# The last two tiles of each chunk, from the eleventh tile on, as three fp32r products of split operands

### What does this kernel compute?

```python
z = rmsnorm(h, norm_g)
proj = jnp.einsum('btd,de->bte', z, w_in)          # (.., 1024) x (1024, 9216)
a_val, a_glu, a_gate, b_h, b_c, b_b, b_gate, m_a, m_b = jnp.split(proj, SPLIT_IDX, axis=-1)
u_a = a_val * jax.nn.sigmoid(a_glu)
c_a, new_buf_a = causal_dwconv(buf_a, u_a, conv_a_w)             # 31 taps
c_a = layernorm(c_a + conv_a_b.astype(c_a.dtype), ln_a_g, ln_a_b)
y_a = jax.nn.silu(c_a) * jax.nn.silu(a_gate)
u_b = b_c * b_h
c_b, new_buf_b = causal_dwconv(buf_b, u_b, conv_b_w)             # 3 taps
y_b = b_b * c_b * jax.nn.silu(b_gate)
merged = (jax.nn.sigmoid(m_a) * jnp.einsum('btc,cd->btd', y_a, w_pa)
          + jax.nn.sigmoid(m_b) * jnp.einsum('btc,cd->btd', y_b, w_pb))
h = h + jnp.einsum('btd,de->bte', merged, w_out)                 # then a final rmsnorm
```

### What does the change do?

44 of the 96 tiles (the last two of each chunk from tile 10 on) no longer use float32 matmuls. Each operand is written as a high part of type float32r (fp32r) and a low part, the rest. ScalarE copies the weights of such a tile from the ring to `w_high`, and GpSimd subtracts to get `w_low`, five tiles ahead, in six buffers each. The moving operands are split likewise, by ScalarE (`moving_high`) and VectorE (`moving_low`), in halves or pairs of blocks. Each block of such a tile is then three fp32r matmuls (high by high, high by low, low by high), with one column more in front so that the count is even. The number of convolution taps behind some tiles and the place of two ScalarE operations also change. `sig` and `xg` now share their memory with `y_high` and `y_low`.

```diff
+SPLIT = [t for t in range(len(TILES)) if t >= 10 and t % PER >= 2]
+PARTS, AHEAD = 6, 5
...
-        x, xg, z, sq = sb("x", K, TX), sb("xg", K, TZ), sb("z", K, TZ), sb("sq", K, TZ)
+        x, z, sq = sb("x", K, TX), sb("z", K, TZ), sb("sq", K, TZ)
...
-        sig, ua = sb("sig", K, TZ), sb("ua", K, TZ)
+        w_high, w_low = sb_split("w_high", PARTS, K, P), sb_split("w_low", PARTS, K, P)
+        ua = sb("ua", K, TZ)
...
+        z_high, z_low = sb_split("z_high", K, 1 + TZ), sb_split("z_low", K, 1 + TZ)
+
+        with nc.sbuf_tensor("sig", [P, K, TZ], F32) as sig, nc.sbuf_tensor("xg", [P, K, TZ], F32) as xg:
+            pass
+        y_high, y_low = sb_split("y_high", K, 1 + TS), sb_split("y_low", K, 1 + TS)
...
         def psum(t):
-            return bank[t % BANKS][:, 0:width(t)]
+            front = t in SPLIT
+            return bank[t % BANKS][:, front:front + width(t)]
+
+        def raw(t):
+
+            return ring[:, t // 2 % HALVES, t % 2, :, :]
+
+        def part(t):
+            return SPLIT.index(t)
...
-                    sp.wait_ge(tile_done, PER // 2 * (i - HALVES + 1))
+
+                    for t in (2 * (i - HALVES), 2 * (i - HALVES) + 1):
+                        if t in SPLIT:
+                            sp.wait_ge(w_low_ready, part(t) + 1)
+                        else:
+                            sp.wait_ge(tile_done, t + 1)
...
+            for t, (kind, j) in enumerate(TILES):
+                if t + AHEAD in SPLIT:
+                    p = part(t + AHEAD)
+                    pool.wait_ge(w_high_ready, p + 1)
+                    G.tensor_tensor(w_low[:, p % PARTS, :, :], raw(t + AHEAD), w_high[:, p % PARTS, :, :].bitcast(F32), ALU.subtract)\
+                        .then_inc(w_low_ready, 1)
...
+            def high_part(t):
+                p = part(t)
+                wait_loaded(act, t // 2)
+                if p >= PARTS:
+
+                    act.wait_ge(tile_done, SPLIT[p - PARTS] + 1)
+                A.activation(w_high[:, p % PARTS, :, :], raw(t), ACT.Copy).then_inc(w_high_ready, 1)
+
+            def moving_high(name, dst, src, js):
+                n = src.shape[2]
+                A.activation(dst[:, js, dst.shape[2] - n:], src[:, js, :], ACT.Copy).then_inc(high_ready[name], 1)
+
+            def front_columns(*parts):
+                for dst in parts:
+                    A.activation(dst[:, :, 0:1], z[:, :, 0:1], ACT.Copy).then_inc(front_ready, 1)
+
+            act.wait_ge(z_ready, 2)
+            front_columns(z_high, z_low)
+            for half in range(2):
+                moving_high("z", z_high, z, slice(KH * half, KH * (half + 1)))
             for t, (kind, j) in enumerate(TILES):
                 if emptied(t)[0]:
                     empty(t)
+                if t >= PER and t + AHEAD in SPLIT:
+                    high_part(t + AHEAD)
+                if kind == "bb" and j % PER == PER - 1:
+                    wait_emptied(act, t)
+                    if j == PER - 1:
+                        front_columns(y_high, y_low)
+                    moving_high("yb", y_high, yb, slice(j + 1 - PER, j + 1))
+                if (kind, j) in (("agate", PER + 1), ("ma", 0)):
+                    half = kind == "ma"
+                    act.wait_ge(ya_ready, half + 1)
+                    moving_high("ya", y_high, ya, slice(PER * half, PER * (half + 1)))
+                if kind == "pa" and j % 2:
+                    act.wait_ge(merged_ready, j + 1)
+                    moving_high("m", z_high, merged, slice(j - 1, j + 1))
...
-                if (kind, j) == ("mb", K - 1):
+                if (kind, j) == ("pb", 3):
                     act.wait_ge(centered, 1)
                     A.activation(sq[:, :, 0:TS], conv_a[:, :, :], ACT.Square).then_inc(c_squared, 1)
+                if (kind, j) == ("pb", K - 1):
...
+            def moving_low(name, dst, src, high, js, n):
+                dve.wait_ge(high_ready[name], n)
+                first = dst.shape[2] - src.shape[2]
+                V.tensor_tensor(dst[:, js, first:], src[:, js, :], high[:, js, first:].bitcast(F32), ALU.subtract)\
+                    .then_inc(low_ready[name], 1)
...
-                    conv_taps(6 if t < AT["bh", 0] else 5)
+                    conv_taps({"glu": 6, "val": 6, "bh": 5, "bc": 4, "bgate": 5, "bb": 4}.get(kind, 5))
...
+                if (kind, j) == ("val", 0):
+                    for half in range(2):
+                        moving_low("z", z_low, z, z_high, slice(KH * half, KH * (half + 1)), half + 1)
+                if kind == "mb" and j in (1, 3):
+                    moving_low("yb", y_low, yb, y_high, slice(PER * (j // 2), PER * (j // 2 + 1)), j // 2 + 1)
                 if kind == "agate" and j % PER == PER - 1:
                     gate_ya(j // PER)
+                if kind == "ma" and j in (1, 3):
+                    moving_low("ya", y_low, ya, y_high, slice(PER * (j // 2), PER * (j // 2 + 1)), j // 2 + 1)
+                if kind == "pa" and j and j % 2 == 0:
+                    moving_low("m", z_low, merged, z_high, slice(j - 2, j), j // 2)
+                if (kind, j) == ("pa", K - 1):
+                    moving_low("m", z_low, merged, z_high, slice(K - 2, K), K // 2)
...
+                split = t in SPLIT
+                if split:
+                    pe.wait_ge(w_low_ready, part(t) + 1)
+                elif c == 0:
                     pe.wait_ge(first_in[q], 16)
-                elif q % 2 == 0:
+                else:
                     wait_loaded(pe, t // 2)
                 if t >= BANKS:
                     wait_emptied(pe, t - BANKS)
-                src = {"out": merged, "pb": yb, "pa": ya}.get(kind, z if c else xg)
+                name = {"out": "m", "pb": "yb", "pa": "ya"}.get(kind, "z")
+                src = {"m": merged, "yb": yb, "ya": ya}.get(name, z if c else xg)
+                high, low = (z_high, z_low) if name in ("m", "z") else (y_high, y_low)
+                columns = width(t) + split
+                if split:
+                    pe.wait_ge(front_ready, 2 if name == "z" else 4)
                 for k in range(K):
                     if t in (0, PER) and k % KH == 0:
                         pe.wait_ge(z_ready if t else xg_ready, k // KH + 1)
@@ -426,8 +524,17 @@
                         pe.wait_ge(ya_ready, k // PER + 1)
                     if (kind, j) == ("out", 0):
                         pe.wait_ge(merged_ready, k + 1)
-                    last = T.matmul(psum(t), ring[:, t // 2 % HALVES, t % 2, k, :], src[:, k, src.shape[2] - width(t):],
-                                    start=(k == 0), stop=(k == K - 1))
+                    if not split:
+                        last = T.matmul(psum(t), raw(t)[:, k, :], src[:, k, src.shape[2] - width(t):], start=(k == 0), stop=(k == K - 1))
+                        continue
+
+                    blocks = 2 if name == "m" else PER
+                    if k % blocks == 0:
+                        pe.wait_ge(low_ready[name], k // blocks + 1)
+                    products = ((w_high, high), (w_high, low), (w_low, high))
+                    for n, (w, rows) in enumerate(products):
+                        last = T.matmul(bank[t % BANKS][:, 0:columns], w[:, part(t) % PARTS, k, :], rows[:, k, rows.shape[2] - columns:],
+                                        start=(k == 0 and n == 0), stop=(k == K - 1 and n == len(products) - 1))
                 last.then_inc(tile_done, 1)
```

More of the change, by code:

```diff
@@ L10 @@
 F32 = mybir.dt.float32
+F32R = mybir.dt.float32r
 CORES = 8
@@ L63, in sb, with sb_split @@
             return ctx.enter_context(nc.sbuf_tensor(name, [P, *shape], F32))
+        def sb_split(name, *shape):
+            return ctx.enter_context(nc.sbuf_tensor(name, [P, *shape], F32R))
         def sem(name):
             return ctx.enter_context(nc.semaphore(name))
-        x, xg, z, sq = sb("x", K, TX), sb("xg", K, TZ), sb("z", K, TZ), sb("sq", K, TZ)
+        x, z, sq = sb("x", K, TX), sb("z", K, TZ), sb("sq", K, TZ)
         cst = sb("cst", K, CONSTS)
         ring = sb("ring", HALVES, PER // 2, K, P)
-        sig, ua = sb("sig", K, TZ), sb("ua", K, TZ)
+        w_high, w_low = sb_split("w_high", PARTS, K, P), sb_split("w_low", PARTS, K, P)
+        ua = sb("ua", K, TZ)
         bh, ub = sb("bh", K, TB), sb("ub", K, TB)
@@ L110, in program @@
             sem("h_squared"), sem("h_added"), sem("h_summed"), sem("h_root"), sem("h_rinv"), sem("hg_ready"), sem("y_ready"), sem("y_last_ready"))
+        w_high_ready, w_low_ready, front_ready = sem("w_high_ready"), sem("w_low_ready"), sem("front_ready")
+        high_ready, low_ready = ({name: sem(f"{name}_{part}_ready") for name in ("z", "yb", "ya", "m")} for part in ("high", "low"))
         state_ready, state_stored, y_stored = sem("state_ready"), sem("state_stored"), sem("y_stored")
@@ L166, in _ @@
             G.memset(ones[:, :], 1.0 / D).then_inc(pool_const, 1)
[L168 to L183, removed]
+            for t, (kind, j) in enumerate(TILES):
```

(24 more changed lines are left out.)

### What did one profiled run look like?

How to read it: one execution, slowest core, us unless ns; L and a number is a source line. 1 busy time by engine, 2 the same in 40 slices (tenths; PEclk the granted TensorE clock), 3 DMA queues, 4 the chain that set the end, 5 groups by cost and what they waited for, 6 DMA issues and landing times.

```text
span 196.4 us, 3748 instructions; the slowest of 8 cores (194.0 to 196.4 us)
## 1 busy us (share of the span) xinstructions
PE 181.8 (93%) x1546; PEld 181.4 (92%) x1546; DVE 106.5 (54%) x356; ACT 34.4 (18%) x86; POOL 10.8 (6%) x30
## 2 busy tenths in 40 slices
PE   0299999999999999999999999999999999999970
PEld 0299999999999999999999999999999999999970
DVE  0616189579979999999699901444101003231114
ACT  3204101101100311101301110432434121001120
POOL 0000000000000000301200000000000000003342
PEclk9999999999999999999999999999999999999997
DMA  5899999999999999999999988887989897000002
GB/s 147 234 343 307 357 325 330 335 334 332 349 330 354 340 315 344 370 302 317 322 324 320 310 330 290 274 305 279 270 327 282 260 322 254 3 0 3 0 0 108
DMA packets 8080, 52.30 MB, mean 266 GB/s; under 512 B 896, under 2 KB 1152, under 8 KB 2176
## 3 DMA queue, kind: packets, MB, share of 16 engines
q1 hardware_dynamic: 7776, 51.54, 79.4%
q10 hardware_dynamic: 288, 0.53, 0.7%
HBM read 51.27 MB, written 0.79 MB: 265 GB/s over the span
## 4 chain that ended last, share of the span: by engine, by line
PE 92%; DMA 4%; DVE 1%; DVEq 0%; ACT 0%; SPq 0%; issue 0%
PE bank L429 92%; DMA ring<-w_first 4%; PE stat L408 1%; DVE rinv_h L396 0%; DVEq L61 0%; DVE h L400 0%; ACT root_h L244 0%; SPq L144 0%; ACT sq L242 0%; DVE h L343 0%
## 5 line engine op out<-in xcount | busy, mean ns | idle before, releaser
L429 PE MATMUL bank<-z,ring 128*128 128x129 f32 (+2 forms) x1088 | 126.5, 279 | 0.0
L429 PEld LDWEIGHTS bank<-z,ring 128*128 128x128 f32 x1088 | 126.4, 191 | 0.0
L288 DVE SCALAR_TENSOR_TENSOR conv_sum<-ua,cst,conv_sum 128x128 f32<-128x128 f32 x232 | 62.0, 348 | 0.0
L429 PE MATMUL bank<-xg,ring 128*128 128x159 f32 x64 | 11.4, 347 | 8.7 <-DMA ring<-w_first 8.7
L429 PEld LDWEIGHTS bank<-xg,ring 128*128 128x128 f32 x64 | 11.1, 230 | 8.7 <-DMA ring<-w_first 8.7
L429 PE MATMUL bank<-gate_b,ring 128*128 128x129 f32 x128 | 14.8, 275 | 0.0
L339 DVE TENSOR_TENSOR mix_a<-bank,mix_a 128x129 f32<-128x129 f32 x8 | 2.3, 292 | 22.9 <-PE bank L429 22.9
L429 PEld LDWEIGHTS bank<-gate_b,ring 128*128 128x128 f32 x128 | 14.6, 191 | 0.0
L429 PE MATMUL bank<-conv_a,ring 128*128 128x129 f32 x128 | 14.5, 274 | 0.0
L429 PE MATMUL bank<-merged,ring 128*128 128x129 f32 x128 | 14.5, 274 | 0.0
L429 PEld LDWEIGHTS bank<-conv_a,ring 128*128 128x128 f32 x128 | 14.4, 191 | 0.0
(11 more groups left out here) (70 smaller groups left out, 72.6 us busy)
## 6 DMA issues: line engine op xcount, KB each, us to landing
ring<-w_halves SPq DMA_DIRECT2D x46, 1024.0 KB, 10.0
ring<-w_first SPq DMA_DIRECT2D x4, 512.0 KB, 9.5
x<-x_t SPq DMA_DIRECT2D x1, 640.0 KB, 6.0
y_t<-h SPq DMA_DIRECT2D x1, 258.0 KB, 2.1
y_t<-h ACTq DMA_DIRECT2D x1, 258.0 KB, 2.1
state_t<-state ACTq DMA_DIRECT2D x1, 256.0 KB, 8.8
cst<-consts SPq DMA_DIRECT2D x1, 152.0 KB, 13.4
past_s<-past SPq DMA_DIRECT2D x1, 128.0 KB, 20.7
```

The source lines that it names most:

```text
L288: V.scalar_tensor_tensor(out=out, in0=u, scalar=const(j, C_WA + i), in1=acc, op0=ALU.mult, op1=ALU.add).then_inc(conv_step, 1)
L429: last = T.matmul(psum(t), ring[:, t // 2 % HALVES, t % 2, k, :], src[:, k, src.shape[2] - width(t):], start=(k == 0), stop=(k == K - 1))
```

### How long did it take before?

| what | value |
|---|---|
| median time (2 runs) | 198.9 us (198.5 to 199.29) |
| profiled execution, its own time | 198.17 us |
| its span, slowest core | 196.4 us (cores 194.0 to 196.4) |
| TensorE matmul (PE) busy | 181.8 us (93%), 1546 instructions |
| VectorE (DVE) busy | 106.5 us (54%) |
| ScalarE (ACT) busy | 34.4 us (18%) |
| GpSimd (POOL) busy | 10.8 us (6%) |
| DMA moved | 52.30 MB, mean 266 GB/s |
| granted TensorE clock, slowest to fastest core | 0.991 to 0.995 of full speed |

### What did the forecast say?

The prediction took TensorE to bound the kernel where the change acts. Its terms summed as 198.9 - 17.5 + 3 = 184.4 us; it predicted 184.5 us, with a range of 177 to 203 us.

### What happened to the run time?

New time over old: 1.191, so slower.

The changed kernel took 236.78 us (median of 9 runs) against 198.57 us before (median of 8). The ratio is 1.191, with a 95% interval of 1.190 to 1.193: 38.2 us slower. One of the 9 runs, at 277 us, is not in the ratio: in it, as in some runs of the experiments, the cores of one die had a lower granted clock, and only runs without that are compared.

A forecast was written before the change was run, and what follows sets the result against it.

The forecast's parts named there:

- the price of an fp32r matmul: In 352 blocks on TensorE, each fp32r matmul was assumed to make a single pass: 55 to 58 ns, three about 170 ns.
- a gain of 17 to 18 us: Three fp32r matmuls replacing two float32 instructions on TensorE were to remove about 50 ns from each of 352 blocks.
- the time of float32: On TensorE, a float32 instruction of 110.8 ns was read as two passes of 129 columns, 54 ns each at 2.4 GHz.
- The way to the other side: On TensorE, four-byte weight loads make each fp32r matmul 110.8 ns: 39 us added, 238 us; slower by over 2% had chance 0.27.
- TensorE as the limit: TensorE was said to bound the kernel where the change acts: matmuls 92% of the chain, no gap between 80 and 160 us.
- what was to be given back: Time lost again to weight fetching and splitting work on VectorE, ScalarE and GpSimd, put at 3 us in all.
- ScalarE's copy: ScalarE's copy of 1,024 elements was to take 1.07 us and fit twice into four tiles.
- VectorE's subtractions: VectorE, 94% busy between 40 and 80 us, was to get further subtractions of about 0.7 us each.
- GpSimd's: GpSimd's 1,024-element subtraction, least certain, was to take over 2 us; over 3.2 us each, GpSimd would set the pace.
- the 3 us in all: Total allowance for weight fetching and splitting work, added back after the 17.5 us gain on TensorE.

### Why was the prediction wrong?

**The step that failed** was the price of an fp32r matmul. The prediction took a single pass of 130 columns, 55 to 58 ns, as its whole cost, and made of it a gain of 17 to 18 us. It took 111 ns, the same as one of the two instructions of a float32 matmul. That gave each 130-column block three times 111 ns, 332 ns, where float32 had two times 112, 223 ns.

**The main cause, stated outright:** a matmul with its own 128 columns of four-byte weights takes at least 111 ns on TensorE, because the load of those weights takes that long, and a stream of 130 columns (54 ns) is too short to cover it. Float32 pays this twice for a block, and the change three times. With the third product alone left out the kernel took 198.5 us, the time of before (198.56 us); with only the splitting work kept and the float32 matmuls put back it took 200.0 us; with only the weight columns cut from 128 to 96 an fp32r matmul fell from 111 to 85 ns, and with 64 or 32 weight columns to 61 or 62 ns; with the moving columns cut to 32 it stayed at 110 ns; with bfloat16 parts a product took 57 ns and the kernel 184.3 us.

The sum from the two traces: 320 blocks of 130 or 132 columns became longer by 3 x 110.6 - 2 x 111.7 = 108.5 ns each, 34.7 us. The 32 blocks of 160 columns became longer by only 332 - 2 x 137 = 58 ns, 1.9 us, as float32 was dearer there. In the chunks that alternate between the two kinds the float32 instruction rose from 111.7 ns (before, 528 of them in 58.98 us of the chain) to 113.1 ns (32 in 3.62 us), about 0.9 us over some 640 instructions: each first one behind an fp32r matmul starts the next after 160 ns in place of 112. That is 37.5 us of the 38.2 us measured.

**Why the time of float32 misled.** The prediction read 110.8 ns as two passes of 129 columns (107.5 ns at 2.4 GHz) and concluded that one pass would take half. (It divided 40 us by 361 rows, which count also the matmuls that only reach into the stretch, each row being 275 ns long; by the chain it is 111.7 ns.) The step is not wrong by itself: with 64 in place of 128 weight columns a float32 instruction of 129 moving columns still started every 110 ns, so its two passes alone need about that time. But with 32 moving columns it took 111 ns, so its weight load needs as much too. At 129 columns the two limits coincide, and one number cannot show that there are two. Nor could the busy time of the weight loads tell, in the kernel before:

```profile
L429 PEld LDWEIGHTS bank<-z,ring 128*128 128x128 f32 x1088 | 126.4, 191 | 0.0
```

They were as busy as the matmuls (181.4 against 181.8 us), but with bfloat16 parts, where the stream set the pace of 57 ns, the loads were busy without a gap as well (2.50 of 2.50 us in a stretch of such products alone). Only another shape or type told the two limits apart.

**The rule that would have told it** is in the Trainium skill, "TensorE: Matmul & The Clock Gate", section "LDWEIGHTS (loading the stationary operand)": a weight load takes its columns divided by 1.2, in ns. By that rule 128 columns take 107 ns; the trace agrees for four-byte weights at full clock, with 111 ns a matmul, and 26 ns for 32 columns where the rule has 27. The rows of the loads themselves are 81 to 85 ns longer than the rule at every width (192 ns for 128 columns, 108 for 32), and at a granted clock of 0.50 fp32r matmuls of 64 moving columns lay 213 ns apart, so there the measurement decides. Its section "Weight-path perf modes — Fast Weight Load (FWL) and DoubleRow" says that the compiler turns on a faster load for 128 weight columns of a type other than FP32. The trace agrees for bfloat16 (98 against 191 ns for a load), and shows that fp32r stands on the side of FP32 (192 ns).

**What was right.** The way to the other side that the prediction named, weights of four bytes loaded for each matmul at 110.8 ns, 238 us, is what happened (236.8 us); it had a chance of 0.27, and no row of before spoke against it. Its sum charged the 32 blocks of 160 columns like the others, 3.5 us where 1.9 us came. TensorE as the limit was right. Of what was to be given back, ScalarE's copy was sized well (1.07 foreseen, 1.05 us), VectorE's subtractions too (about 0.7 foreseen, 0.69 to 0.81 us), GpSimd's was within its bounds (over 2 us foreseen, 2.38 us), and the 3 us in all were fair: the splitting work without the new matmuls cost 1.5 us. Where products really took 57 ns, as with bfloat16 parts, 320 blocks saved about 2 x 111.7 - 3 x 57 = 52 ns each and the 32 of 160 columns 2 x 137 - 3 x 69 = 67 ns, 18.8 us together, and the kernel gained 14.3 us. So 4.5 us went back, more than the 3 us foreseen. In that run TensorE waited once for 2.3 us on the sum into `merged`, behind two VectorE operations that took 2.08 and 2.35 us beside GpSimd's subtractions, in place of 0.29 and 0.43 us. Some 1.1 us are the pauses at the changes of kind (3.63 / 32 = 113.4 ns for a float32 instruction in place of 111.7, 640 times). The rest was not traced to single causes.

### What carries over to other kernels?

Cost a matmul by the larger of two times, the stream of its moving columns and the load of its stationary columns, with some ns above it (3 to 14 here), and count loads, not only passes: splitting one float32 product into three products with stationary tiles of their own adds loads. Four-byte parts with 128 weight columns need a stream of about 256 columns before a single pass counts; with some 130 tokens, parts of two bytes gained 7%, at coarser arithmetic, where fp32r lost 19%. When one number fits one explanation well, a second limit may lie at the same place: change the shape of one operand in a short run and see whether the time moves.

### What did the runs show of the hardware that was not expected?

**An fp32r matmul costs more than the larger of its two times.** At 256 columns it took 120 ns where the stream alone has 107 and the load 111; at 384 it took 174 ns for a stream of 160; with 64 or 32 weight columns it took 61 or 62 ns for a stream of 54 to 55. A bfloat16 product took 57 ns for a stream of 54. Where the surplus comes from is not shown.

**A VectorE operation of 0.29 us took 2.33 us beside a GpSimd one.** Timeline of the kernel with two products (start us, length us, engine, line, operation):

```profile
173.13 0.29 DVE L414 TENSOR_TENSOR merged<-mix_a,mix_b 128x129 f32<-128x129 f32 x1
...
174.37 2.34 POOL L204 TENSOR_TENSOR w_low<-ring,w_high 128x1024 fp32r<-128x1024 f32 x1 [1.63 <-ACT w_high L255]
174.53 2.33 DVE L414 TENSOR_TENSOR merged<-mix_a,mix_b 128x129 f32<-128x129 f32 x1
```

The VectorE sum of two operands began inside GpSimd's subtraction and ended 0.15 us after it. In the changed kernel its mean was 917 ns, against 294 ns before:

```profile
L414 DVE TENSOR_TENSOR merged<-mix_a,mix_b 128x129 f32<-128x129 f32 x8 | 7.3, 917 | 0.3
```

Of these eight, the four that no subtraction overlapped took 0.29 us each; the other four began inside one, took 1.64, 1.75, 2.44 and 0.33 us, and each ended 0.12 to 0.16 us after it. No run here took GpSimd's work away alone, so that the one held up the other is read from this pattern and not shown by an experiment. The 31-tap convolution, whose running sum lies in PSUM, kept its 347 ns (348 before). The Trainium skill, "GPSIMD Engine Reference", section "1. Specifications", says that GpSimd's SBUF interfaces are shared with VectorE, with contention for VectorE instructions that have two inputs in SBUF; both rows agree with that.

**TensorE's granted clock fell while its rows say busy.** In the run with other numbers of moving columns, the page's clock line of the slowest core (the span in 40 slices, tenths of full speed):

```profile
PEclk9999999976866598799999999997799999999997
```

The first fall, from the ninth slice, is in the chunks whose fp32r matmuls had 32, 64 and 96 columns, the second in those whose float32 matmuls had 32; there it slowed the fp32r matmuls of 256 columns behind them (7.29 us for 48 on this core, 5.76 us on core 7 at a clock of 1.00). Before and after the change the clock is at full speed in all slices but the last. On core 5 the clock fell while fp32r matmuls of 64 columns ran (start us, length us, engine, line, operation):

```profile
85.77 0.28 PE L540 MATMUL bank<-z_low,w_high 128*128 128x64 f32 x1
85.88 0.31 PE L540 MATMUL bank<-z_high,w_low 128*128 128x64 f32 x1
...
86.65 0.40 PE L540 MATMUL bank<-z_high,w_high 128*128 128x64 f32 x1
86.86 0.40 PE L540 MATMUL bank<-z_low,w_high 128*128 128x64 f32 x1
```

The end of these matmuls and the float32 ones of 129 columns behind them, same core (stretch; its length; busy us and instructions of PE, PEld, DVE, ACT, POOL; granted clock; DMA share; GB/s):

```profile
86.20:87.10 0.90, 0.90 (x6) 0.90 (x6) 0.00 (x0) 0.00 (x0) 0.00 (x0) 0.50 0.91 346
88.00:93.00 5.00, 5.00 (x26) 5.00 (x25) 4.93 (x22) 0.59 (x4) 0.46 (x1) 0.52 0.25 97
```

The starts went from 0.11 to 0.21 us apart (111 to 213 ns). At 1.2 GHz 64 columns stream in 53 ns, so it is the weight load that took twice as long. From 88 to 93 us TensorE counts as busy for all 5 us, but at a granted clock of 0.52, near the lower of its two levels (1.2 GHz), and it ran 26 instructions where it runs about 45 at full clock. "Busy" in these rows says nothing of the clock or of how much the array has to stream.
